# A gated recurrence whose level grams move only the right tokens

## The chip, the core and the metric

The program runs on one core of a Trainium2 chip. The metric is the device time of one execution in microseconds (us). Before the change three executions took 2542.69, 2543.23 and 2545.43 us; the median is 2543.23.

## The reference, cut to what matters

Two blocks follow each other on 512 tokens of width 1024. The last layer mixes the tokens by a gated recurrence with eight heads of 128 key and 128 value channels; the change lies in it alone.

```python
def step(state, chunk):
    qc, kc, gc, vc = chunk
    G = jnp.cumsum(gc, axis=2)
    inter = jnp.einsum('bhtd,bhde->bhte', qc * jnp.exp(G), state)
    diff = G[:, :, :, None, :] - G[:, :, None, :, :]
    decay = jnp.exp(jnp.where(causal[:, :, None], diff, -jnp.inf))
    A = jnp.einsum('bhtd,bhsd,bhtsd->bhts', qc, kc, decay)
    intra = jnp.einsum('bhts,bhse->bhte', A, vc)
    ...
```

A[t, s] is the sum over channels d of q[t, d] k[s, d] exp(G[t, d] - G[s, d]) for s <= t. The decay differs by channel, so A isn't one matrix product.

## The kernel before, in words

The kernel is one program for five engines with semaphores written by hand. `stage_hgrn` (L2361 to L2796) is the recurrence. It works on tiles of 128 tokens (TT = 4 tiles) and eight heads (GH); P is 128, SEQ 512. Channels lie on partitions and tokens along the row.

**How A is made.** The causal triangle of a tile is cut into levels: at level lev, with m = 2^lev, the tile is cut into blocks of 2m tokens, and the pairs (s in the left half, t in the right half of the same block) belong to that level. Seven levels (m = 1 to 64) and the diagonal give all pairs. With a middle token per block the exponent splits in two parts that are both at most zero: `diff` (L2687) makes mid - G for the left halves (L2698) and G - mid for the right halves (L2699), each one VectorE operation over 256 tokens; `decay` (L2486) takes the exponential on ScalarE, 512 elements; `mult` (L2701) multiplies the left halves by k (L2713) and the right halves by q (L2714) into one buffer X of 512 tokens. `gram` (L2578) multiplies X by itself, tile by tile, on TensorE: 128 weight columns (all tokens of the tile), 128 moving columns, in float32, which is two instruction pairs (weight load, matmul) a tile, eight a gram. The results go to PSUM bank 4 or 5 by turns. `keep` (L2716) brings them to AT: the diagonal (lev -1) by a product with the identity (L2724), each level by a predicated copy of 128 x 512 under a mask (L2727). `gram` waits for the keep of two grams before, since it reuses that bank. So a head has eight grams and eight keeps; the diagonal's gram multiplies k and q as they are.

**What runs beside it.** TensorE projects the next heads' forget, query, gate and value columns (`half`, L2537: 12 products of 512 moving columns each, L292 to L294), and each engine has a slot for each level (`pe_slot` L2608, `act_slot` L2492, `dve_slot` L2730) in which that other work is placed by hand. `dve_slot` begins with the product of the next level and the difference three levels ahead and ends with the keep of its own level. Between stand, by slot: the low halves of the weights for the projections (`low`, L2434), which wait for the high halves that ScalarE makes (L260); the scan that sums log f (L2676), which waits for four sigmoids and a logarithm on ScalarE (`sigmoids`, L2461, with a table load on either side, L2468 and L2472; L2474 is the logarithm); k, q and gate (L2679, L2682, L2685); the state (L2738, L2746, L2781, L2784) and the output (L2753, L2759, L2768, L2790). In slot 2 TensorE turns three tiles of decayed k (L2624), ScalarE copies them (L2521, slot 3), and in slot 4 TensorE multiplies them with the values (L2634). The output products of the head before (`out`, L2597 and L2598) stand on TensorE in slot 0, behind the first two grams and half a projection.

The order of each engine's work is fixed by the program; no planner is involved. The queues of DMAs (SP's for weights, ScalarE's for the masks, L2440) aren't reordered.

## Time and profile before

| | |
|---|---|
| median of three executions | 2543.23 us |
| the profiled execution | 2549.52 us, its span 2547.7 us |
| mean granted TensorE clock of the profiled execution | 0.985 |
| TensorE busy with matmuls, share of the span | 95% |
| VectorE, ScalarE, GpSimd | 41%, 32%, 31% |
| the recurrence, first keep of head 0 to the next stage's first matmul | 1813.39 to 2068.77 us |

The span runs from the first to the last instruction of one execution, taken by the profiler; matmul ends are modelled. Start times are microseconds from the span's start. A head is told by three marks: G is the start of its first gram, K of its first keep (L2724), P of L2634. Heads are numbered 0 to 7.

### The profile page before, as it was taken

The numbers are of one execution on the slowest core, as the hardware profiler recorded it, in microseconds if no ns is written. First come the engines' busy times: TensorE is split into PE (matmuls) and PEld (weight loads), VectorE is DVE, ScalarE is ACT, GpSimd is POOL, SyncE is SP. The second block draws the span as 40 slices with busy tenths as digits, with TensorE's granted clock in tenths as the row PEclk, the third lists the DMA queues.
The fourth block names the chain that finished last, engine by engine and source line by source line (L and its number), as shares of the span: only waits on it lengthen the run. The fifth ranks groups of instructions, "written<-read, shape, count | busy, mean of one in ns | idle before, by whom it ended". The sixth has DMA issues, their size and how long they took to land.

```text
span 2547.7 us, 42527 instructions
## 1 busy us (share of the span) xinstructions
PE 2411.7 (95%) x17888; PEld 1953.2 (77%) x17888; DVE 1051.2 (41%) x1634; ACT 811.0 (32%) x1198; POOL 782.4 (31%) x386
## 2 busy tenths in 40 slices
PE   6998988879999999999999999999999989999999
PEld 5656777778878888884578888887888768888887
DVE  3554466653343222054544223042677745222023
ACT  3212434423232222222433222122455523222222
POOL 2122222233443444441024444442000023444443
PEclk9999999999999999999999999999999989999999
DMA  6112200012333333341022333332222122333322
GB/s 179 45 33 69 67 4 4 4 48 73 99 108 92 99 91 115 99 140 40 1 67 86 96 99 98 108 108 86 75 59 67 59 74 70 96 99 99 108 91 91
DMA packets 259275, 200.21 MB, mean 79 GB/s; under 512 B 13702, under 2 KB 239725, under 8 KB 258736
## 3 DMA queue, kind: packets, MB, share of 16 engines
q1 hardware_dynamic: 248272, 183.39, 23.8%
q10 hardware_dynamic: 10848, 14.54, 1.8%
q8 instruction: 123, 2.02, 0.3%
q14 instruction: 32, 0.26, 0.0%
HBM read 195.80 MB, written 2.10 MB: 78 GB/s over the span
## 4 chain that ended last, share of the span: by engine, by line
PE 83%; DVE 9%; ACT 4%; issue 2%; PEld 1%; POOL 1%; ACTq 0%; DMA 0%; DVEq 0%; PEldq 0%
PE psum_banks L292 22%; PE psum_banks L294 22%; PE psum_banks L293 22%; PE psum_banks L2024 2%; PE psum_banks L1040 2%; PE psum_banks L483 1%; PE psum_banks L2583 1%; PE psum_banks L2049 1%; PE psum_banks L1781 1%; PE psum_banks L908 1%; PE psum_banks L2048 1%; DVE rwkv_buffer L1264 1%; PE psum_banks L490 1%; PE psum_banks L1022 1%; PE psum_banks L2064 1%
## 5 line engine op out<-in xcount | busy, mean ns | idle before, releaser
L271 POOL TENSOR_TENSOR weights_lo<-weight_ring,weights_hi 128x1024 fp32r<-128x1024 f32 x262 | 627.5, 2396 | 1356.5 <-ACT weights_hi L260 1314.2
L292 PE MATMUL psum_banks<-x_by_channel_hi,weights_hi 128*128 128x512 f32 (+1 forms) x1696 | 655.8, 387 | 9.9 <-DVE weights_lo L2434 5.9
L294 PE MATMUL psum_banks<-x_by_channel_hi,weights_lo 128*128 128x512 f32 (+1 forms) x1696 | 648.3, 382 | 0.0
L293 PE MATMUL psum_banks<-x_by_channel_lo,weights_hi 128*128 128x512 f32 (+1 forms) x1696 | 648.1, 382 | 0.0
L260 ACT ACTIVATE weights_hi<-weight_ring 128x1024 fp32r<-128x1024 f32 x264 | 279.6, 1059 | 965.1 <-PE psum_banks L294 956.0
L292 PEld LDWEIGHTS psum_banks<-x_by_channel_hi,weights_hi 128*128 128x128 f32 x1696 | 320.0, 189 | 78.1 <-issue 14.7
L294 PEld LDWEIGHTS psum_banks<-x_by_channel_hi,weights_lo 128*128 128x128 f32 x1696 | 319.8, 189 | 62.5
L293 PEld LDWEIGHTS psum_banks<-x_by_channel_lo,weights_hi 128*128 128x128 f32 x1696 | 320.1, 189 | 59.9 <-issue 0.2
L1874 DVE TENSOR_TENSOR hidden_lo<-ffn_buffer,hidden_hi 128x512 f32 (+1 forms) x66 | 122.5, 1857 | 413.6 <-ACT hidden_hi L1837 413.6
L292 PE MATMUL psum_banks<-weights_hi,hidden_hi 128*128 128x512 f32 x480 | 187.2, 390 | 0.8 <-issue 0.8
L1740 DVE SCALAR_TENSOR_TENSOR psum_banks<-x_by_token,psum_banks 128x1024 f32<-128x1024 f32 x24 | 29.4, 1224 | 382.1 <-PE psum_banks L294 382.1
L294 PE MATMUL psum_banks<-weights_hi,hidden_lo 128*128 128x512 f32 x480 | 186.9, 389 | 0.0
L293 PE MATMUL psum_banks<-weights_lo,hidden_hi 128*128 128x512 f32 x480 | 186.8, 389 | 0.0
L1331 POOL TENSOR_TENSOR rwkv_buffer<-rwkv_buffer,rwkv_table_buffer 128x256 f32<-128x256 f32 x80 | 60.5, 790 | 178.6 <-DVE rwkv_buffer L1268 158.0
L292 PEld LDWEIGHTS psum_banks<-weights_hi,hidden_hi 128*128 128x128 f32 x480 | 90.1, 188 | 21.0 <-issue 1.9
L294 PEld LDWEIGHTS psum_banks<-weights_hi,hidden_lo 128*128 128x128 f32 x480 | 90.1, 188 | 18.9
L293 PEld LDWEIGHTS psum_banks<-weights_lo,hidden_hi 128*128 128x128 f32 x480 | 90.1, 188 | 18.8
L2490 ACT ACTIVATE hgrn_buffer<-hgrn_buffer 128x512 f32<-128x512 f32 x56 | 35.3, 630 | 117.4 <-DVE hgrn_buffer L2699 117.3
L2583 PE MATMUL psum_banks<-hgrn_buffer 128*128 128x128 f32 x448 | 61.3, 281 | 5.0 <-DVE hgrn_buffer L2714 4.5
L1869 DVE TENSOR_TENSOR ffn_buffer<-ffn_buffer,psum_banks 128x512 f32<-128x512 f32 x66 | 44.6, 676 | 51.0 <-ACT ffn_buffer L1847 51.0
L2583 PEld LDWEIGHTS psum_banks<-hgrn_buffer 128*128 128x128 f32 x448 | 58.1, 196 | 8.5 <-DVE hgrn_buffer L2714 5.6
L1040 PE MATMUL psum_banks<-rwkv_buffer,rwkv_buffer 64*64 64x64 f32 x2304 | 59.6, 220 | 3.6 <-ACT rwkv_buffer L827 1.7
(423 smaller groups left out, 3563.1 us busy)
## 6 DMA issues: line engine op xcount, KB each, us to landing
weight_ring<-in_ffn_w_in SPq DMA_DIRECT2D x88, 512.0 KB, 3.8
weight_ring<-in_ffn_w_down SPq DMA_DIRECT2D x66, 512.0 KB, 3.5
weight_ring<-in_w_in SPq DMA_DIRECT2D x43, 512.0 KB, 4.0
weight_ring<-in_hgrn_w_in SPq DMA_DIRECT2D x32, 512.0 KB, 4.0
weight_ring<-in_ffn_w_gate SPq DMA_DIRECT2D x22, 512.0 KB, 3.8
weight_ring<-in_ffn_w_up SPq DMA_DIRECT2D x22, 512.0 KB, 3.8
weight_ring<-in_ple_w_gate SPq DMA_DIRECT2D x16, 512.0 KB, 3.4
weight_ring<-in_w_o SPq DMA_DIRECT2D x8, 512.0 KB, 3.6
```

Source lines behind the costliest of these rows:

```text
L260: nc.scalar.activation(whi[:, at % SPLITS, :], ring[:, at % SLOTS, :], ACT.Copy).then_inc(hi_done, 1)
L271: nc.gpsimd.tensor_tensor(wlo[:, j % SPLITS, :], ring[:, j % SLOTS, :], whi[:, j % SPLITS, :].bitcast(F32), ALU.subtract).then_inc(lo_done, 1)
L292: nc.tensor.matmul(bank, lh, rh, start=first, stop=False)
L293: nc.tensor.matmul(bank, lh, rl, start=False, stop=False)
L294: return nc.tensor.matmul(bank, ll, rh, start=False, stop=last)
L1040: last = mm(PS[hf_(h) if to == "T" else b, 2 * d + (p if to == "T" else 1 - p), hf_(tt if to == "T" else TT + tt)], lhs[b, d, unit(tt, p), ...
L1331: nc.gpsimd.tensor_tensor(LTm[:, n % 2, q], LT[:, q // 2, TT * (q % 2):TT * (q % 2) + TT, :], spread(levels[:, 2 * lev + q // 2, :], 4), A ...
L1869: v.tensor_tensor(pr[:, h, :], sg[:, h, :], PS[:, bank(i, 2 * h), :], ALU.mult).then_inc(prod, 1)
L1874: v.tensor_tensor(tile_of(hT[1], n), hv[:, h, :], tile_of(hT[0], n).bitcast(F32), ALU.subtract).then_inc(hid, 1)
L2024: last = nc.tensor.matmul(PS[:, m % 4, :], lhs, rhs, start=(k == 0), stop=(k == 1))
L2490: nc.scalar.activation(E[:, n % 3, :], E[:, n % 3, :], ACT.Exp).then_inc(e_done, 1)
L2583: last = nc.tensor.matmul(PS[:, 4 + g % 2, ts_], lhs[:, ts_], rhs[:, ts_], start=True, stop=True)
```

## The change

The levels move half the tokens. Only the right tokens of each block are the columns of A that a level fills, so `gram` now takes the whole tile as weights and only the right tokens as moving columns: 64 instead of 128, read out of X in runs of m. The masks get that shape too (128 x 256 over the four tiles), and `keep` copies 256 elements instead of 512, to every right column of AT. At level 6 the right tokens of a tile are one half and the left the other, so no mask is left and a plain copy of 64 partitions does it.

The diagonal and level 0 become one product. With m = 1 the left factor of level 0 is exp(0) = 1, so its weights are k itself, as for the diagonal. The right factor x0 = q exp(G_t - G_(t-1)) for the odd tokens is laid behind q in a buffer of 192 columns a tile (`qx`), and one gram with 192 moving columns gives both. Level 0 needs one difference, one product and an exponential of 256 elements only. Its results lie in both banks 4 and 5, two tiles in each; the waits on `lev_kept` follow: the first gram waits for all keeps of the head before, and level 1's gram for level 0's keep.

The last levels use narrower weights: the rightmost m tokens are nobody's left half, so levels 4, 5 and 6 load 112, 96 and 64 weight columns.

```diff
-            q, k, G, gate, AT = T2(), T2(), T2(), T2(), T2()
+            k, G, gate, AT = T2(), T2(), T2(), T2()
+            qx = a(2, TT, P + P // 2)
+            q, x0 = qx[:, :, :, 0:P], qx[:, :, :, P:]
...
-                    nc.scalar.activation(E[:, n % 3, :], E[:, n % 3, :], ACT.Exp).then_inc(e_done, 1)
+                    z = E[:, n % 3, :] if n % LEVELS else E[:, n % 3, 0:HALF_SEQ]
+                    nc.scalar.activation(z, z, ACT.Exp).then_inc(e_done, 1)
...
+            def left_rows(m):
+                return P - m if m >= 16 else P
...
-            def gram(e, g, lhs, rhs):
-                wait(e, lev_kept, g - 1)
+            def first_bank(tt):
+                at = tt % 2 * (P + P // 2)
+                return PS[:, 4 + tt // 2, at:at + P + P // 2]
+
+            def gram(e, h, lev):
+                z, n, m = h % 2, h * LEVELS + lev, 1 << lev
+                e.wait_ge(x_done, n + 1)
+                wait(e, lev_kept, KEPT * h + (max(lev, 2) if lev else 0))
                 for tt in range(TT):
                     ts_ = slice(tt * P, (tt + 1) * P)
-                    last = nc.tensor.matmul(PS[:, 4 + g % 2, ts_], lhs[:, ts_], rhs[:, ts_], start=True, stop=True)
+                    if lev:
+                        X_ = Xx[:, n % 2, ts_]
+                        right = X_.rearrange("p (b s c) -> p b s c", s=2, c=m)[:, :, 1, :]
+                        rows = left_rows(m)
+                        last = nc.tensor.matmul(PS[0:rows, 4 + n % 2, tt * P // 2:(tt + 1) * P // 2], X_[:, 0:rows], right, start=True,
+                                                stop=True)
+                    else:
+                        last = nc.tensor.matmul(first_bank(tt), k[:, z, ts_], qx[:, z, tt, :], start=True, stop=True)
                 last.then_inc(lev_mm, 1)
...
             def pe_slot(e, h, lev):
-                z, n = h % 2, h * LEVELS + lev
                 if lev == 0:
                     e.wait_ge(q_ready, h + 1)
                     e.wait_ge(k_ready, h + 1)
-                    gram(e, h * NL, k[:, z, :], q[:, z, :])
-                e.wait_ge(x_done, n + 1)
-                gram(e, gram_no(n), Xx[:, n % 2, :], Xx[:, n % 2, :])
+                gram(e, h, lev)
...
+                if m == 1:
+                    v.tensor_tensor(E[:, n % 3, 0:HALF_SEQ].rearrange("p (b c) -> p b c", c=1), gr, gl, ALU.subtract).then_inc(d_done, 1)
+                    return
...
+                if m == 1:
+                    v.tensor_tensor(x0[:, z], right_of(q[:, z], 1).rearrange("p t b c -> p t (b c)"),
+                                    E[:, n % 3, 0:HALF_SEQ].rearrange("p (t b) -> p t b", t=TT), ALU.mult).then_inc(x_done, 1)
+                    return
...
             def keep(e, h, lev):
...
+                elif lev == 0:
+                    odd = at.rearrange("p (u t b s) -> p u t b s", u=2, t=2, s=2)[:, :, :, :, 1]
+                    ins = v.copy_predicated(odd, levels[:, 0, :].rearrange("p (u t b) -> p u t b", u=2, t=2), first[:, :, :, P:])
                 else:
-                    m = levels[:, lev, :].rearrange("p (o c) -> p o c", o=1).broadcast_to([P, TT, P])
-                    ins = v.copy_predicated(at3, m, src)
+                    rows = left_rows(m)
+                    right = at[0:rows].rearrange("p (b s c) -> p b s c", s=2, c=m)[:, :, 1, :]
+                    src = PS[0:rows, 4 + n % 2, 0:HALF_SEQ].rearrange("p (b c) -> p b c", c=m)
+                    if lev == LEVELS - 1:
+                        ins = v.tensor_copy(right, src)
+                    else:
+                        ins = v.copy_predicated(right, levels[0:rows, lev, :].rearrange("p (b c) -> p b c", c=m), src)
                 ins.then_inc(lev_kept, 1)
```

The mask table has six rows of 256 for seven of 128, and the last use of q, in the state's part, reads the buffer with its new pitch.

## Rows read from the trace of the kernel before

**Rows 1.** The page: shares of the chain that ended last, by engine.
```profile
PE 83%; DVE 9%; ACT 4%; issue 2%; PEld 1%; POOL 1%; ACTq 0%; DMA 0%; DVEq 0%; PEldq 0%
```
**Rows 2.** Windows from K to K: length, busy time (instructions) by engine, clock, DMA.
```profile
1912.75:1946.34 33.59, 32.86 (x193) 28.58 (x192) 26.38 (x57) 17.58 (x35) 0.00 (x0) 1.00 0.22 64
...
2013.51:2044.80 31.29, 24.98 (x141) 21.69 (x140) 26.61 (x54) 16.62 (x34) 4.74 (x2) 0.87 0.16 51
```
**Rows 3.** Waits in head 3, 1912.75 to 1946.34: total us, times, longest.
```profile
ACT hgrn_buffer L2490 <- DVE hgrn_buffer L2699: 19.3, 7, 3.5
DVE weights_lo L2434 <- ACT weights_hi L260: 3.3, 2, 1.6
DVE hgrn_buffer L2676 <- ACT hgrn_buffer L2474: 2.6, 1, 2.6
DVE hgrn_buffer L2759 <- ACT hgrn_buffer L2514: 1.1, 1, 1.1
```
**Rows 4.** Timeline of VectorE in head 3: start, length, line, operation, shapes.
```profile
1914.49 0.42 DVE L2714 TENSOR_TENSOR hgrn_buffer<-hgrn_buffer,hgrn_buffer 128x256 f32<-128x256 f32 x1
1914.83 0.42 DVE L2698 TENSOR_TENSOR hgrn_buffer<-hgrn_buffer 128x256 f32<-128x256 f32 x1
...
1943.91 0.73 DVE L2727 COPY_PREDICATED hgrn_buffer<-hgrn_buffer,psum_banks 128x512 f32<-128x512 uint32 x1
```
**Rows 5.** Timeline of TensorE in head 3.
```profile
1910.44 1.05 PE L2583 MATMUL psum_banks<-hgrn_buffer,hgrn_buffer 128*128 128x128 f32 x8
...
1928.23 1.06 PE L2583 MATMUL psum_banks<-hgrn_buffer 128*128 128x128 f32 x8
1930.02 0.94 PE L2634 MATMUL psum_banks<-hgrn_buffer,hgrn_buffer 128*128 128x128 f32 x6 [0.73 <-ACT hgrn_buffer L2521]
...
1944.04 1.05 PE L2583 MATMUL psum_banks<-hgrn_buffer,hgrn_buffer 128*128 128x128 f32 x8
```
**Rows 6.** Timelines of weight loads (PEld) and of matmuls in two earlier stages.
```profile
342.11 0.56 PEld L1040 LDWEIGHTS psum_banks<-rwkv_buffer,rwkv_buffer 64*64 64x64 f32 x32
...
343.17 0.43 PEld L1040 LDWEIGHTS psum_banks<-rwkv_buffer,rwkv_buffer 64*64 64x64 f32 x11
343.66 0.97 PEld L913 LDWEIGHTS psum_banks<-half_ones,rwkv_buffer 128*128 128x128 f32 x8
...
1176.69 7.03 PE L2024 MATMUL psum_banks<-mla_buffer,mla_buffer 128*128 128x512 f32 x16
```
**Rows 7.** Groups by line and form, whole span: count, busy us, mean ns, idle before.
```profile
L1040 PEld LDWEIGHTS psum_banks<-rwkv_buffer,rwkv_buffer 64*64 64x64 f32 x2304 | 55.8, 135 | 7.0 <-issue 3.5 <-ACT rwkv_buffer L827 3.1
...
L913 PEld LDWEIGHTS psum_banks<-half_ones,rwkv_buffer 128*128 128x128 f32 x64 | 7.7, 191 | 4.0 <-ACT rwkv_buffer L871 2.8 <-ACT rwkv_buffer L898 0.8
```
**Rows 8.** The same for predicated copies, and L2699 by its line (min/median/max ns).
```profile
L2727 DVE COPY_PREDICATED hgrn_buffer<-hgrn_buffer,psum_banks 128x512 f32<-128x512 uint32 x56 | 40.7, 726 | 1.0 <-PE psum_banks L2583 0.4
L1265 DVE COPY_PREDICATED rwkv_buffer<-rwkv_table_buffer,psum_banks 128x256 f32<-128x256 uint32 x16 | 6.9, 432 | 0.0
...
L2699 DVE TENSOR_TENSOR hgrn_buffer<-hgrn_buffer x56: 412/420/431, 1801.7 to 2054.8; 128x256 f32<-128x256 f32 x56
```
**Rows 9.** Timelines at the start of the stage.
```profile
1806.31 0.47 PE L292 MATMUL psum_banks<-x_by_channel_hi,weights_hi 128*128 128x512 f32 x1 [0.62 <-DVE weights_lo L2434]
...
1813.39 0.69 DVE L2724 TENSOR_TENSOR hgrn_buffer<-psum_banks,ident 128x512 f32<-128x512 f32 x1 [3.47 <-PE psum_banks L2583]
...
1830.37 0.94 PE L2634 MATMUL psum_banks<-hgrn_buffer,hgrn_buffer 128*128 128x128 f32 x6 [1.24 <-ACT hgrn_buffer L2521]
```
**Rows 10.** Timelines at its end, and the next stage's first matmuls.
```profile
2035.21 2.14 DVE L2713 TENSOR_TENSOR hgrn_buffer<-hgrn_buffer,hgrn_buffer 128x256 f32<-128x256 f32 x1
...
2040.70 2.05 PE L2583 MATMUL psum_banks<-hgrn_buffer,hgrn_buffer 128*128 128x128 f32 x8 [0.89 <-DVE hgrn_buffer L2727]
...
2069.79 0.63 PE L294 MATMUL psum_banks<-weights_hi,hgrn_out_lo 128*128 128x512 f32 x1
...
2074.48 0.39 PE L293 MATMUL psum_banks<-weights_lo,hgrn_out_hi 128*128 128x512 f32 x1
```

More of the change, by code:

```diff
@@ L115, in shape_constants @@
     lv = []
-    for m in (1, 2, 4, 8, 16, 32, 64):
+    for m in (1, 2, 4, 8, 16, 32):
         blk, left = i // (2 * m), (i // m) % 2 == 0
-        lv.append((blk[:, None] == blk[None, :]) & left[:, None] & ~left[None, :])
+        right = np.tile((np.arange(P // 2) // m)[None, :], (1, TT))
+        lv.append((blk[:, None] == right) & left[:, None])
     c["gl_level"] = np.stack(lv).astype(np.uint32)
@@ L2363, in stage_hgrn @@
             oT = a.split("hgrn_out", GH, SEQ)
-            levels = a(LEVELS, P).bitcast(U32)
+            levels = a(LEVELS - 1, TT * P // 2).bitcast(U32)
             restart = a(SEQ)
@@ L2399, in stage_hgrn @@
             w = tiles_of(t["hgrn_w_in_2"][0])
-            NL = LEVELS + 1
+            KEPT = LEVELS + 1
             NG = GH * LEVELS
+            HALF_SEQ = SEQ // 2
             COLS = (D, 0, 3 * D, 2 * D)
@@ L2413, in chunk_of, with blocks, right_of @@
                 return CHUNKS + j if h == GH and j <= Q_ else CHUNKS + SPLITS
-            def gram_no(n):
-                return (n // LEVELS) * NL + n % LEVELS + 1
+            def blocks(z, m):
+                return z.rearrange("p (t b s c) -> p t b s c", t=TT, s=2, c=m)
+            def right_of(z, m):
+                return z.rearrange("p t (b s c) -> p t b s c", s=2, c=m)[:, :, :, 1, :]
+            def left_rows(m):
+                return P - m if m >= 16 else P
             def sp(e):
@@ L2589, in out @@
                 mm = nc.tensor.matmul
-                e.wait_ge(lev_kept, (h + 1) * NL)
+                e.wait_ge(lev_kept, (h + 1) * KEPT)
                 e.wait_ge(state_step, upto(STATE, h, "end"))
@@ L2681, in channels @@
                         e.wait_ge(g_sig, 4 * h + 3)
-                        v.tensor_tensor(q[:, z, :], sg[:, 0, :], PS[:, Q_, :], ALU.mult).then_inc(q_ready, 1)
+                        v.tensor_tensor(q[:, z], t3(sg[:, 0, :]), t3(PS[:, Q_, :]), ALU.mult).then_inc(q_ready, 1)
                     else:
@@ L2713, in mult @@
-                v.tensor_tensor(xv[:, :, 0, :], blk(k[:, z, :])[:, :, 0, :], ev[:, :, 0, :], ALU.mult)
-                v.tensor_tensor(xv[:, :, 1, :], blk(q[:, z, :])[:, :, 1, :], ev[:, :, 1, :], ALU.mult).then_inc(x_done, 1)
-            def keep(e, h, lev):
-                v, g = nc.vector, h * NL + lev + 1
-                e.wait_ge(lev_mm, g + 1)
-                wait(e, lev_kept, g)
-                src, at3 = t3(PS[:, 4 + g % 2, :]), t3(AT[:, h % 2, :])
-                if lev < 0:
-                    m = ident[:, :].rearrange("p (o c) -> p o c", o=1).broadcast_to([P, TT, P])
-                    ins = v.tensor_tensor(at3, src, m, ALU.mult)
-                else:
-                    m = levels[:, lev, :].rearrange("p (o c) -> p o c", o=1).broadcast_to([P, TT, P])
-                    ins = v.copy_predicated(at3, m, src)
+                if m == 1:
+                    v.tensor_tensor(x0[:, z], right_of(q[:, z], 1).rearrange("p t b c -> p t (b c)"),
+                                    E[:, n % 3, 0:HALF_SEQ].rearrange("p (t b) -> p t b", t=TT), ALU.mult).then_inc(x_done, 1)
+                    return
@@ new lines, in mult @@
+                xv, ev, kv = blocks(Xx[:, n % 2, :], m), blocks(E[:, n % 3, :], m), blocks(k[:, z, :], m)
+                v.tensor_tensor(xv[:, :, :, 0, :], kv[:, :, :, 0, :], ev[:, :, :, 0, :], ALU.mult)
+                v.tensor_tensor(xv[:, :, :, 1, :], right_of(q[:, z], m), ev[:, :, :, 1, :], ALU.mult).then_inc(x_done, 1)
+            def keep(e, h, lev):
+                v, n, m = nc.vector, h * LEVELS + max(lev, 0), 1 << max(lev, 0)
+                e.wait_ge(lev_mm, n + 1)
+                wait(e, lev_kept, KEPT * h + lev + 1)
+                at = AT[:, h % 2, :]
+                first = PS[:, 4:6, 0:2 * (P + P // 2)].rearrange("p b (t c) -> p b t c", t=2)
+                pairs = lambda z_: z_.rearrange("p (b t) c -> p b t c", b=2)
+                if lev < 0:
+                    eye = ident[:, :].rearrange("p (u o c) -> p u o c", u=1, o=1).broadcast_to([P, 2, 2, P])
+                    ins = v.tensor_tensor(pairs(t3(at)), first[:, :, :, 0:P], eye, ALU.mult)
+                elif lev == 0:
+                    odd = at.rearrange("p (u t b s) -> p u t b s", u=2, t=2, s=2)[:, :, :, :, 1]
+                    ins = v.copy_predicated(odd, levels[:, 0, :].rearrange("p (u t b) -> p u t b", u=2, t=2), first[:, :, :, P:])
+                else:
+                    rows = left_rows(m)
[5 more added lines that the diff above has]
+                        ins = v.copy_predicated(right, levels[0:rows, lev, :].rearrange("p (b c) -> p b c", c=m), src)
@@ L2749, in dve_slot @@
                         e.wait_ge(qg_step, upto(QG, h, "ends"))
-                        v.tensor_tensor(qG[:, z], qG[:, z], t3(q[:, z, :])[:, 1:, :], ALU.mult).then_inc(qg_step, 1)
+                        v.tensor_tensor(qG[:, z], qG[:, z], q[:, z, 1:, :], ALU.mult).then_inc(qg_step, 1)
                     if h:
```

4 lines of the change are left out of this document (1 added, 3 removed).

## The prediction

> **What bounds the kernel now.** I read the profile in four steps. First the chain that ended last: TensorE holds 83% of it, VectorE 9% and ScalarE 4% [rows 1]. That sum covers stages with different limits, and the change touches one of them, so the second view is the windows of the recurrence stage, cut at the start of each head's first keep (`keep` of the diagonal, L2724) [rows 2]. Four heads in a row (heads 2 to 5) last 33.58 to 33.59 us; one stands in the rows, head 3. It has TensorE busy for 32.86 us of 33.59, VectorE for 26.38 and ScalarE for 17.58. TensorE seems to be the bound. Third, the waits inside that head [rows 3]: TensorE waits 0.73 us once, at L2634, for ScalarE (L2521) [rows 5]. VectorE waits only for ScalarE: 3.3 us for the high halves of weights (L260), 2.6 us for the logarithm (L2474), 1.1 us for L2514. It never waits for TensorE. ScalarE waits only for VectorE (L2699). So VectorE and ScalarE hold each other in a loop that TensorE doesn't enter: VectorE works or waits for ScalarE all of 33.59 us, and TensorE, which would be done sooner, waits for that loop. The period of a head is the VectorE/ScalarE loop, with TensorE less than a microsecond behind it. That is what the reader should take from rows 2 and 3 together: both resources have to get cheaper, and the slower one of the two new loops is the new period.
>
> Fourth, the timeline gives the marks of the head [rows 4, 5]. G, its first gram, starts at 1910.44; K, the first keep, at 1912.75 (the window's edge); P, L2634, at 1930.02; the next G at 1944.04; the last keep of the head starts at 1943.91 and takes 0.73, so ends at 1944.64; the next K is at 1946.34, the window's other edge. Hence G to P 19.58, of which TensorE would need 1928.23 + 8 x 0.111 - 1910.44 = 18.68; K to P 17.27; P to G 14.02; P to the end of the last keep 14.62; and from there to the next K 1.70, five VectorE operations that need nothing of TensorE.
>
> **TensorE's terms.** One product of the program is two instruction pairs, load and matmul (8 pairs for four tiles) [rows 5]. What does a pair cost when the columns that move are halved? L913 loads 128 weight columns and moves 2: eight loads take 0.97 us from first start to last end, one takes 0.19 [rows 6, 7], so (0.97 - 0.19)/7 = 0.111 us each. The grams with 128 moving columns go at the same rate: eight in 1.05 with some 0.27 for the last, (1.05 - 0.27)/7 = 0.111 [rows 5]. So a gram is bound by loading its weights as much as by its columns, and levels 1 to 3 (128 weight columns, 64 moving) gain nothing. With 64 weight columns and four tiles in turn, L1040 makes 32 loads in 0.56 with one at 0.135: 7 rounds in some 0.41, 0.058 per load of a tile [rows 6, 7]. A straight line between 64 and 128 gives 0.098 for 112 columns and 0.085 for 96. Sixteen moves of 512 columns at L2024 take 7.03, at most 0.44 each and about 0.43 without the last one's tail, so 192 columns take 0.162 [rows 6].
> - First gram: 16 x 0.111 = 1.78 becomes 8 x 0.162 = 1.30: 0.48 saved, before P.
> - Level 4 (112 columns): 8 x 0.013 = 0.11 saved, before P. Level 5 (96): 8 x 0.026 = 0.21, after P. Level 6 (64): 8 x 0.053 = 0.42, after P.
> - Going from 64-column weights to 128 and back has a price. The last load of L1040 starts at 343.17 + 0.43 - 0.135 = 343.46, its matmul some 0.05 behind it, and L913's first load comes at 343.66: 0.15 after that matmul, where in the grams each load starts with the matmul ahead of it [rows 6, 7]. The bounds for a gram are 0 (only the order of waits is seen there) and 0.5; I take twice this gap, 0.32, nearest to the row. Level 6 then saves 0.10.
>
> The page TensorEngine Tiling (Array Packing) of the Trainium skill, section Key Properties, says that changing the tiling mode drains TensorE. The gap above agrees with it. Without a drain this gram would save 0.42 and a head 0.32 more, some 2 us in all; a drain as in the row makes the narrowest weights nearly worthless.
>
> **VectorE's terms.** The full predicated copy (512 elements) takes 726 ns, one of 256 elements 432 ns in the rwkv stage (L1265) [rows 8]: each of seven keeps saves 0.29. The last is a plain copy of 256 on 64 partitions; I price it like the others. Bounds: 0 (if the step in the output costs what the masked half did) to 0.30. Level 0 has one difference and one product fewer, each 0.42 long and started 0.34 apart [rows 4]: 0.33 each. Its exponential on ScalarE halves, but nothing waits for that one. The larger mask (0.79 MB for 0.46) is loaded at the stage's start and first used 40 us later; cost nothing, and at most about 1 us if weights were late behind it.
>
> Where these lie: K to P runs through keeps 0 and 1 (VectorE, then L260, L2434, L2514, the sigmoids, L2474, L2521), so 17.27 - 0.59 = 16.68. Keep 2 lies beside the 2.6 us wait for the logarithm and gives nothing. P to the end of the last keep holds keeps 3 to 6, the difference and the product: 14.62 - 1.18 - 0.67 = 12.77.
>
> **The new waits.** The first gram fills both banks, so it waits for all keeps of the head before; behind it on TensorE stand the next head's projection half and the output products. It also waits for level 0's product, long done. The first keep waits for the whole first gram: 7 x 0.162 + 0.33 + 0.05 = 1.52 after G. Level 1's gram waits for keep 0, some 3 us ahead of it.
>
> **The sum for a steady head.** P comes 18.68 - 0.59 = 18.09 after G by TensorE, or 1.52 + 16.68 = 18.20 by the loop. P to the next G: TensorE 14.02 - 0.21 - 0.10 = 13.71; the last keep ends at 12.77, so the new wait costs nothing (0.9 us of cover; gone, it would cost TensorE each us beyond). The next K: 12.77 + 1.70 = 14.47 by VectorE, 13.71 + 1.52 = 15.23 by the gram. Period 18.20 + 13.71 = 31.91 instead of 33.6; TensorE alone 31.80, VectorE alone 31.15. TensorE becomes the bound.
> - Start: TensorE waits for L2434 at 1806.31, behind level 0's difference: 0.33 saved [rows 9].
> - Head 0: K, 1813.39, waits for the gram, and P is 1830.37, behind ScalarE as in head 3 [rows 9]. K comes 1.52 after G instead of 7 x 0.111 + 0.28 + 0.05 = 1.10; 0.59 + 0.31 - 0.42 = 0.48 saved.
> - Head 1, in which TensorE doesn't wait: G to P 18.68 becomes 18.20, and 0.31: 0.79.
> - Heads 2 to 5: 4 x (33.59 - 31.91) = 6.7.
> - Head 6 from G to P: 19.58 - 18.20 = 1.38.
> - P to K of head 7, 31.29 - 17.27 = 14.02 [rows 2]: there VectorE bounds, and TensorE, after pauses, has fallen to 1.2 GHz (2.05 us for a gram that takes 1.05 elsewhere) [rows 10]. Saved 0.3 + 0.3 + 0.33 + 0.3, and about 0.33 more where L2713 stood 2.14 us while GpSimd worked: 1.56. The first gram at half clock takes 7 x 0.32 + 0.45 = 2.7 where 1.70 of other work covers it: 1.0 lost. Net 0.5.
> - Head 7, K to the end, is VectorE's: seven keeps, 2.07.
>
> Together 0.33 + 0.48 + 0.79 + 6.7 + 1.38 + 0.5 + 2.07 = 12.25. The profiled span 2547.7 would become 2535.4. The profiled execution took 2549.52, 6.3 above the median of 2543.23; I take the same saving off the median: 2531.0.
>
> **Rivals.** (a) The saved elements don't shorten the keeps: VectorE's loop then sets the period. P comes 1.52 + 17.27 = 18.79 after G, the last keep ends 13.95 later and now holds up the next gram: 32.8 a head. 0.33 + 4 x 0.8 + about 0.2 in the other heads (the later K eats their gain) gives 3.7, so 2539.5. For it: the output is now written with a step. Against it: the 432 ns row, and differences, which step by two elements at level 0, last 0.42 at all levels (56 of them, 412 to 431 ns) [rows 8]. (b) Slower: the moving columns of levels 1 to 6 are read with steps, runs as short as two elements. If such a stream needed four times its time, 64 columns would take 0.213 and a head 24 x 0.102 + 8 x (0.115 + 0.128 + 0.155) = 5.6 more; period 37.5, 5.1 and 4.8 lost in heads 0 and 1, 4 x 3.9 after, the rest about even: 25 us slower, 2568. It decides from 33.59 - 31.91 = 1.7 us a head, 0.035 for each of 48 pairs, that is from 0.147 a pair. Against it: L2024 moves blocks of 128 out of a wider row at full rate [rows 6]; no row has runs of two. (c) The clock at the end: 13 matmuls of the next stage, from 2068.77 on, run at 1.2 GHz after TensorE's pauses, 0.63 long and 0.43 apart where others are 0.39 and 0.23 [rows 10]. If the shorter end spares them, 2.6 us more: with no drain and a gram at full clock as well, 2.6 + 2 + 1 off, 2525.5. (d) The change doesn't do what it says: the narrow forms are loaded at full width; 0.4 a head back, 2533.5, inside my range.
>
> **How the numbers follow.** Forecast 0.71, (d) 0.02, (c) 0.09, (a) 0.13, (b) 0.05. 0.2% (5.1 us) is about what a measurement of this kernel tells from no change. Faster: forecast, (d) and (c), 0.82; same: (a), 0.13; slower: (b), 0.05. The range goes from (c) to 2537.5, which takes in (d) and half of the saving of the keeps; (a) and (b), 0.18, are left out. Predicted 2531.0.
>
> **What would show it.** G to G of heads 2 to 5 near 31.9; TensorE's wait at L2634 under 0.3; keeps at 0.43; eight pairs in 0.89 at levels 1 to 3, 0.78, 0.68 and 0.46 at 4 to 6, with a gap ahead of and behind the last; the first keep waiting for TensorE, and the first gram not for the keep, except in head 7. A period of 32.8 means (a), one above 33.6 (b); keeps at 0.43 with an unchanged period would mean that the loop was read wrongly.

## The result, and the profile after

The median goes from 2544.62 us (14 runs) to 2538.02 (14 runs): ratio 0.9976, 95% interval 0.9969 to 0.9984, 6.6 us less. Forecast were 2531.0 and a range of 2525.5 to 2537.5. The sign was right, the size was half of what was forecast, and the time lies 0.5 above the range. That half microsecond is the base's: I took 12.25 off a median of three runs, 2543.23; with more runs before stands at 2544.62 (the median hardly feels the one execution of the 14 that took 5242.81), 1.4 higher, and at 2545.0 to 2547.4 in later sessions. The small saving isn't the base's: 6.6 for 12.25.

One number looks like a full hit and is none. The profiled span fell from 2547.7 to 2535.4, 12.3 us, where I had 2535.4. Windows cut at the first keep of the stage (K of head 0), before, then after (length; busy us and instructions of PE, PEld, DVE, ACT, POOL; clock; DMA share; GB/s):
```profile
0.00:1813.39 1813.39, 1705.24 (x14334) 1356.70 (x14335) 718.05 (x1072) 555.18 (x793) 581.84 (x302) 0.98 0.26 77
1813.39:2547.70 734.31, 706.42 (x3556) 596.47 (x3554) 333.14 (x563) 255.79 (x406) 200.51 (x84) 0.99 0.27 82
```
```profile
0.00:1807.42 1807.42, 1702.58 (x14333) 1355.61 (x14334) 717.37 (x1069) 555.29 (x794) 581.40 (x302) 0.99 0.26 78
1807.42:2535.40 727.98, 700.13 (x3492) 588.65 (x3490) 317.32 (x549) 253.74 (x405) 200.62 (x84) 0.98 0.27 83
```
Six of the twelve microseconds lie ahead of the first keep, where the change owns at most a third of one. From the first keep to the end, 734.31 became 727.98. From here on I use this stretch (called **the rest**): it is 6.2 shorter on the mean of two profiles of before (734.2), close to the 6.6 of the medians. The forecast for it was 12.25, less 0.33 for the start, plus 0.42 since the first keep itself comes later: 12.3. So 6.1 us are missing, and the experiments had to find them.

The chain of the page, and the windows and waits that answer to [rows 1 to 3]; head 3 is now 1904.34 to 1936.80:
```profile
PE 81%; DVE 9%; ACT 4%; issue 3%; PEld 1%; POOL 1%; ACTq 0%; DMA 0%; DVEq 0%; PEldq 0%
```
```profile
1904.34:1936.80 32.46, 31.92 (x185) 27.31 (x184) 24.27 (x54) 17.36 (x35) 0.00 (x0) 1.00 0.23 66
2001.67:2032.54 30.87, 23.22 (x137) 20.35 (x136) 24.74 (x51) 16.73 (x34) 4.94 (x2) 0.86 0.15 51
```
```profile
DVE weights_lo L2445 <- ACT weights_hi L261: 3.3, 2, 1.6
DVE hgrn_buffer L2699 <- ACT hgrn_buffer L2485: 2.9, 1, 2.9
DVE hgrn_buffer L2755 <- issue: 1.4, 2, 0.7
DVE hgrn_buffer L2798 <- ACT hgrn_buffer L2526: 1.1, 1, 1.1
...
PE psum_banks L2657 <- ACT hgrn_buffer L2533: 0.5, 1, 0.5
```
The period is 32.45 and not 31.91. The first keep (L2755) now waits 0.7. The profile names no releaser, but the keep starts 0.10 behind the first gram's end (1902.78 + 1.46, below). The line counts the wait twice, as the next head's begins inside the window. TensorE still waits 0.54 at P, now L2657, where the forecast left 0.1. So the loop through VectorE and ScalarE still seems to be the bound; keeps_behind will show it. The timeline of TensorE, answering to [rows 5], has its own terms close to the forecast:
```profile
1902.78 1.46 PE L2609 MATMUL psum_banks<-hgrn_buffer,hgrn_buffer 128*128 128x192 f32 x8
...
1908.39 1.00 PE L2606 MATMUL psum_banks<-hgrn_buffer 128*128 128x64 f32 x8
1909.21 0.47 PE L293 MATMUL psum_banks<-x_by_channel_hi,weights_hi 128*128 128x512 f32 x1
...
1921.50 0.94 PE L2657 MATMUL psum_banks<-hgrn_buffer,hgrn_buffer 128*128 128x128 f32 x6 [0.54 <-ACT hgrn_buffer L2533]
...
1925.04 0.81 PE L2606 MATMUL psum_banks<-hgrn_buffer 128*96 128x64 f32 x8
1925.66 0.48 PE L293 MATMUL psum_banks<-x_by_channel_hi,weights_hi 128*128 128x512 f32 x1
...
1931.46 0.39 PE L295 MATMUL psum_banks<-x_by_channel_hi,weights_lo 128*128 128x512 f32 x1
1931.78 0.68 PE L2606 MATMUL psum_banks<-hgrn_buffer 128*64 128x64 f32 x8
1932.39 0.50 PE L293 MATMUL psum_banks<-x_by_channel_hi,weights_hi 128*128 128x512 f32 x1
...
1935.24 1.46 PE L2609 MATMUL psum_banks<-hgrn_buffer,hgrn_buffer 128*128 128x192 f32 x8
```
G to K is 1.56 (forecast 1.52), and P to the next G 13.74 (13.71). What failed is K to P: 1904.34 to 1921.50 is 17.16, before it was 17.27, and the forecast had 16.68. The keeps, by line and form (count, busy us, mean ns), answering to [rows 8], show why:
```profile
L2766 DVE COPY_PREDICATED hgrn_buffer<-hgrn_buffer,psum_banks 128x256 f32<-128x256 uint32 x24 | 12.5, 522 | 0.0
...
L2758 DVE COPY_PREDICATED hgrn_buffer<-hgrn_buffer,psum_banks 128x256 f32<-128x256 uint32 x8 | 5.9, 737 | 0.8
...
L2766 DVE COPY_PREDICATED hgrn_buffer<-hgrn_buffer,psum_banks 112x256 f32<-112x256 uint32 x8 | 3.5, 438 | 0.0
L2766 DVE COPY_PREDICATED hgrn_buffer<-hgrn_buffer,psum_banks 96x256 f32<-96x256 uint32 x8 | 3.5, 436 | 0.2 <-PE psum_banks L2606 0.2
L2764 DVE COPY hgrn_buffer<-psum_banks 64x256 f32<-64x256 f32 x8 | 3.3, 410 | 0.0
```
Level 0's keep (L2758) has 256 elements and takes 737 ns, as long as the 512 elements before. The mean of 522 over 24 hides two kinds of the same shape; the timeline of head 3 parts them into level 1, 2 and 3:
```profile
1911.12 0.73 DVE L2766 COPY_PREDICATED hgrn_buffer<-hgrn_buffer,psum_banks 128x256 f32<-128x256 uint32 x1
...
1914.81 0.43 DVE L2766 COPY_PREDICATED hgrn_buffer<-hgrn_buffer,psum_banks 128x256 f32<-128x256 uint32 x1
...
1921.73 0.40 DVE L2766 COPY_PREDICATED hgrn_buffer<-hgrn_buffer,psum_banks 128x256 f32<-128x256 uint32 x1
```
Levels 2 to 6 got the forecast length; levels 0 and 1 kept their full one, and these two are the ones on the way from K to P. What VectorE does next starts 0.54 behind the start of keep 0 (1905.13 to 1905.67), where it was 0.63 before and 0.34 is what a keep of 0.43 gives: each of the two saved some 0.1 and not 0.29.

The other loss is at the end. Windows of head 7 (K to the last keep's end) and of the 14 us behind it, before and then after:
```profile
2044.80:2061.24 16.44, 11.08 (x78) 9.84 (x76) 14.54 (x35) 5.34 (x18) 0.00 (x0) 0.93 0.01 1
2061.24:2075.00 13.76, 8.71 (x34) 6.95 (x35) 2.31 (x5) 2.18 (x11) 0.00 (x0) 0.75 0.24 77
```
```profile
2032.54:2048.01 15.47, 12.14 (x75) 11.03 (x74) 13.26 (x34) 4.23 (x15) 0.00 (x0) 0.72 0.01 2
2048.01:2062.00 13.99, 8.94 (x31) 7.39 (x32) 2.31 (x5) 2.18 (x11) 0.00 (x0) 0.64 0.23 73
```
The granted clock of head 7 is 0.72 where it was 0.93: TensorE, which stood at 1.2 GHz ahead of head 7 in both kernels, fell to it a second time, from 2041.0 to 2051.2. In the repeat of before (the first experiment) head 7 stands at 0.84, so some of this happens without the change. The part behind the last keep got 0.95 longer (486.46 to 487.41), though nothing in it was changed. From K of head 7 to the end the two kernels take 502.90 and 502.88, where the forecast had 2.07 saved. Head 7's last output products, first before, then, with the first gram of the head and two of its waits, after:
```profile
2061.62 0.39 PE L2597 MATMUL psum_banks<-hgrn_buffer,hgrn_buffer 128*128 128x128 f32 x2
...
2062.07 0.39 PE L2597 MATMUL psum_banks<-hgrn_buffer,hgrn_buffer 128*128 128x128 f32 x2
```
```profile
2029.55 2.90 PE L2609 MATMUL psum_banks<-hgrn_buffer,hgrn_buffer 128*128 128x192 f32 x8 [3.47 <-DVE hgrn_buffer L2764]
...
2038.47 1.10 PE L2606 MATMUL psum_banks<-hgrn_buffer 128*128 128x64 f32 x8 [1.52 <-DVE hgrn_buffer L2743]
...
2040.93 1.11 PE L2631 MATMUL psum_banks<-ident,hgrn_buffer 128*128 128x128 f32 x4 [1.36 <-DVE hgrn_buffer L2798]
...
2048.66 0.64 PE L2623 MATMUL psum_banks<-hgrn_buffer,hgrn_buffer 128*128 128x128 f32 x2
2049.09 0.64 PE L2624 MATMUL psum_banks<-hgrn_buffer,hgrn_buffer 128*128 128x128 f32 x2
```
Before, two steps from line to line took 0.45; now one takes 0.43. The next stage's first products do gain: 10 of them are slow and not 13.

### The profile page after: what moved, and what is told of

The parts are those of the page before. It is cut to its first block, busy times and chain, and to the rows that moved or that the text cites. A ratio compares the mean times of both kernels' runs of the same rounds, so it can differ in the third digit from the quotient of the medians.

```text
span 2535.4 us, 42383 instructions
## 1 busy us (share of the span) xinstructions
PE 2402.7 (95%) x17824; PEld 1944.3 (77%) x17824; DVE 1034.7 (41%) x1618; ACT 809.0 (32%) x1198; POOL 782.0 (31%) x386
## 4 chain that ended last, share of the span: by engine, by line
PE 81%; DVE 9%; ACT 4%; issue 3%; PEld 1%; POOL 1%; ACTq 0%; DMA 0%; DVEq 0%; PEldq 0%
PE psum_banks L293 22%; PE psum_banks L295 22%; PE psum_banks L294 22%; PE psum_banks L2025 2%; PE psum_banks L1041 2%; PE psum_banks L484 1%; PE psum_banks L2050 1%; PE psum_banks L1782 1%; PE psum_banks L909 1%; PE psum_banks L2049 1%; DVE rwkv_buffer L1265 1%; PE psum_banks L491 1%; PE psum_banks L2065 1%; PE psum_banks L1023 1%; ACT weights_hi L261 1%
## 5 line engine op out<-in xcount | busy, mean ns | idle before, releaser
L2502 ACT ACTIVATE hgrn_buffer<-hgrn_buffer 128x512 f32<-128x512 f32 (+1 forms) x56 | 33.5, 598 | 113.2 <-DVE hgrn_buffer L2725 100.8
L1870 DVE TENSOR_TENSOR ffn_buffer<-ffn_buffer,psum_banks 128x512 f32<-128x512 f32 x66 | 44.6, 676 | 51.0 <-ACT ffn_buffer L1848 51.0
L1669 POOL TENSOR_TENSOR held_weights_lo<-weight_ring,held_weights_hi 128x1024 fp32r<-128x1024 f32 x12 | 28.7, 2414 | 107.9 <-ACT held_weights_hi L1661 107.9
L1873 DVE TENSOR_TENSOR ffn_buffer<-ffn_buffer,psum_banks 128x512 f32<-128x512 f32 x66 | 45.4, 688 | 39.4 <-PE psum_banks L295 38.8
```

The lines of the kernel that those rows point to most:

```text
L1870: v.tensor_tensor(pr[:, h, :], sg[:, h, :], PS[:, bank(i, 2 * h), :], ALU.mult).then_inc(prod, 1)
L1873: v.tensor_tensor(hv[:, h, :], pr[:, h, :], PS[:, bank(i, 2 * h + 1), :], ALU.mult).then_inc(hid_f, 1)
L2502: nc.scalar.activation(z, z, ACT.Exp).then_inc(e_done, 1)
```

## The experiments

"The rest" is read in each profile between its first keep and its end; the ratios are against before, run on the same chip at the same time.

**Before once more.** No edit.

> The kernel before, unchanged. In the two profiles the first keep of the recurrence stage starts at 1813.39 before and at 1807.42 after, 5.97 us apart, of which the change owns at most the 0.33 of level 0's difference; from there to the end the profiles are 6.3 apart (734.3 and 728.0). Theory: the profiled execution of before was late by some 5.6 us ahead of the stage for reasons outside the change, so that the forecast of a 12.25 us shorter span came true for a wrong reason. It expects the first keep at 1808 to 1810 in this profile, the stage unchanged (33.6 us a head, 247.9 from the first keep to the last keep's end), and a span of some 2542. Rival: the change also shortens the time ahead of the stage, for instance by the layout of the arrays; then this profile has the first keep at 1813 again.

2545.01 us, ratio 1.0001 (0.9992 to 1.001). First keep at 1808.98, rest 734.04:
```profile
1808.98:2543.02 734.04, 707.10 (x3556) 597.36 (x3554) 333.16 (x563) 255.75 (x406) 200.50 (x84) 0.98 0.26 82
```
The stage repeats within 0.3 us; what lies ahead of it doesn't. In the profiles of kernels that don't move the first keep it starts between 1807.4 and 1813.4, with almost the same program up to there. A difference of two spans carries that spread of 6 us, as much as the whole effect. The theory holds, and the agreement of 2535.4 with 2535.4 is chance. What makes the time ahead of the stage vary stays open.

**Runs of four in the first two keeps.** The values go to wrong columns, in the same number. The edit at level 1, with the mask's shape to match; level 0 the same way:
```diff
-                    right = at[0:rows].rearrange("p (b s c) -> p b s c", s=2, c=m)[:, :, 1, :]
-                    src = PS[0:rows, 4 + n % 2, 0:HALF_SEQ].rearrange("p (b c) -> p b c", c=m)
+                    right = at[0:rows].rearrange("p (b s c) -> p b s c", s=2, c=max(m, 4))[:, :, 1, :]
+                    src = PS[0:rows, 4 + n % 2, 0:HALF_SEQ].rearrange("p (b c) -> p b c", c=max(m, 4))
```


> The kernel after, in which the keeps of levels 0 and 1 write their 256 values to runs of four columns (every second four) and not to runs of one and two; the values land in the wrong columns, nothing else is changed. In the profile of after these two take 0.74 and 0.73 us, those of levels 2 to 6 0.40 to 0.44. Theory (short runs in the output of the masked copy cost double): both take about 0.43, K to P of a steady head goes from 17.16 to 16.6, the period from 32.45 to 31.9, and the kernel is some 4.5 us faster than after (0.55 in each of 8 heads), about 11 faster than before, ratio near 0.9957. Rival (place, not pattern: something that runs beside them at the start of a head, or the banks of the first product, slows them): both stay above 0.7 and the period at 32.45.

**Plain copies in the first two keeps.** The masks are left out there, so the result is wrong here too.
```diff
-                    ins = v.copy_predicated(odd, levels[:, 0, :]..., first[:, :, :, P:])
+                    ins = v.tensor_copy(odd, first[:, :, :, P:])
...
-                    if lev == LEVELS - 1:
+                    if lev in (1, LEVELS - 1):
```


> The kernel after, in which the keeps of levels 0 and 1 are plain copies to the same columns (runs of one and of two); the masks are left out there, so values that the mask held back are written too. Theory A (it is the masked copy that pays for short runs): both take 0.41, like the unmasked copy of level 6, and the period goes to 31.9, some 4.5 us faster than after. Theory B (any write of VectorE with such runs pays): both stay above 0.7, the period at 32.45. Against B: the differences of levels 1 and 2 write runs of two and four in 0.42.

2535.65 us, 0.9961 (0.9948 to 0.9975), and 2533.25, 0.9958 (0.9944 to 0.9971). In both the period is 32.00, K to P 16.72, and the rest 724.4: 3.6 less than after. Level 0's keep, by form, in the first kernel and levels 0 and 1 in the second:
```profile
L2759 DVE COPY_PREDICATED hgrn_buffer<-hgrn_buffer,psum_banks 128x256 f32<-128x256 uint32 x8 | 3.5, 433 | 0.8
```
```profile
L2758 DVE COPY hgrn_buffer<-psum_banks 128x256 f32<-128x256 f32 x8 | 3.4, 426 | 0.8
L2764 DVE COPY hgrn_buffer<-psum_banks 128x256 f32<-128x256 f32 x8 | 3.4, 420 | 0.0
```
Same place, same banks, same number of elements: 0.43 masked with runs of four, 0.43 and 0.42 unmasked with runs of one and two, 0.74 and 0.73 only where both come together. It is the masked copy whose output has short runs. The gain of 3.6 is under the 4.5 that I expected, since a keep's neighbour starts before it ends: it comes 0.54 behind the start of a long keep and 0.34 behind that of a short one, so the head gives 0.45 back and not 0.55. And K to P as short as forecast leaves a period of 32.00, not TensorE's own (31.69, below): TensorE's weight load at P still waits 0.2 for ScalarE.

**The first gram apart again.**
```diff
+                    gram(e, h, -1)
                 gram(e, h, lev)
...
+                    if lev < 0:
+                        last = nc.tensor.matmul(PS[:, 4 + g % 2, ts_], k[:, z, ts_], q[:, z, tt, :], ...)
```


> The kernel after, but the diagonal and level 0 are two products in two banks again (128 and 64 moving columns), so that the first keep waits for the diagonal's alone and a gram waits for the keep two grams back. Theory (the period is the loop first gram, first keep, ..., P): the first keep comes 1.1 after G and not 1.56, TensorE spends 0.32 more (1.78 for 1.46), so P comes 18.18 + 0.32 = 18.5 after G where it is 18.72; 0.2 a head saved over six heads, and some 0.9 in front of head 7, where the merged product runs at half clock, 2.90 long with 3.47 of waiting ahead of it; together about 2 us faster than after. Rival (TensorE is the bound, as forecast): each head gets 0.3 longer, 2 us slower than after.

2535.74 us, 0.9964 (0.9952 to 0.9976); rest 724.3, 3.7 less than after; since the first keep comes 0.4 sooner behind its gram, 4.1 from the first gram to the end, where 2 were expected. G to P is 18.51 in every head, as worked out, and the period 32.18; the five steady heads give 1.3 of the 4.1 and head 0 gives 0.4. From head 6's first gram to head 7's first keep it is 1.8, mostly because that keep no longer stands behind a merged product at half clock. From there to the last keep's end 0.4 is lost, and the part behind it is 1.1 shorter (486.3 for 487.4), with a granted clock of 0.76 in its first 14 us for 0.64: that much of the gain is the clock's and not the loop's. The merged product saves TensorE time where TensorE isn't the bound, and delays the loop that is. My new wait, "the first keep waits for the whole first gram", was priced right (1.56 for 1.52) but not recognised as a loss.

**Full weights at levels 4 to 6.**
```diff
-                        rows = left_rows(m)
+                        rows = P
```


> The kernel after, but levels 4 to 6 load all 128 weight columns again (the products write rows that the keeps don't read). Start to start, the grams of levels 1 to 3 take 0.81 to 0.84 in the profile of after, level 5 0.62, level 6 0.70 with its gaps. Theory (the narrow loads save what the forecast said): level 5 goes back to 0.81, level 6 to 0.81, level 4's 0.1 is lost in the wait at P; P to the next G goes from 13.73 to 14.03, the period from 32.45 to 32.75, some 2 us slower than after, most of it from level 5. Rival (the drain around the 64-column weights eats it all, or the narrow forms are loaded at full width): the period stays within 0.1 of 32.45 and the time is after's.

2542.65 us, 0.9992 (0.9983 to 1.0001); rest 733.4. P to the next G is 14.02 for 13.73 and the period 32.72, as expected, so the narrow loads are worth 0.28 a head. The total is 4.6 above after by the medians and not 2; in this profile TensorE stood at half clock for 3.4 us in head 0 (that head took 33.88 for 32.02) and for 24 us from head 7 on. Whether the wider loads brought that on or this execution did isn't separated, so only the period is used.

**Keeps behind the products.** In the order of VectorE alone:
```diff
+                if lev in (1, 2) and h < GH:
+                    if lev == 1:
+                        wait(e, o_done, h - 1)
+                        keep(e, h, -1)
+                    keep(e, h, lev - 1)
...
-                if h < GH:
+                if h < GH and lev >= 2:
                     keep(e, h, lev)
```


> The kernel after, with three keeps put later in VectorE's order and nothing else: the keeps of the diagonal and of level 0 stand behind the products and differences of slot 1, just ahead of the wait of 1.6 us for ScalarE's high halves (L261), and the keep of level 1 behind those of slot 2, ahead of the wait of 1.1 us for L2526. Theory (the period is set by VectorE's way from the first gram to P, in which ScalarE waits for differences that stand behind the keeps): the 1.33 and 0.51 us of these keeps move into waits, the wait of 0.54 at P is gone, TensorE bounds: 18.18 + 13.73 = 31.9 a head for 32.45, G to G; 3.3 us less over six heads, up to 4.5 with heads 0 and 7. Rival A: the logarithm was the later end (ScalarE's sigmoids wait for the product of G_ on TensorE), and the period stays above 32.2. Rival B: TensorE's grams now wait for the later keeps, and the period grows.

> The kernel before with the same three keeps moved. There TensorE waits 0.73 to 0.9 at P in heads 2 to 5. Theory: these waits go, the period goes from 33.58 to 32.7 to 32.8, TensorE's own time, some 4 us less in all with head 7's; and the change, measured on top of the moved keeps, would be worth TensorE's terms alone, some 0.85 a head. Rival (TensorE's time there is longer than the view says): the period stays above 33.2.

On after: 2532.01 us, 0.9947 (0.9933 to 0.996), rest 719.4, period 31.69. On before: 2537.24, 0.9971 (0.9962 to 0.998), rest 725.5, period 32.59. The rest flatters both, as the first keep itself now comes 1.4 and 2.3 later behind its gram; from the first gram to the end it is 722.3 for 729.5 of after, 7.2 less, and 728.9 for 735.3 of before, 6.4 less. That is more than I expected on either. On after, steady heads are 0.2 shorter than the 31.9 worked out, and head 0, where TensorE waits 2.1 at P in after, gives 1.7. TensorE waits for nothing in a steady head of either. One head each, after and then before, from first keep to first keep:
```profile
1907.79:1939.49 31.70, 31.70 (x184) 27.25 (x183) 24.64 (x55) 17.52 (x34) 0.00 (x0) 1.00 0.23 67
```
```profile
1905.99:1938.58 32.59, 32.59 (x192) 28.52 (x191) 26.79 (x57) 17.73 (x34) 0.00 (x0) 1.00 0.23 65
```
That the order of three keeps alone takes 0.76 and 1.0 off a head, with TensorE's work unchanged, shows directly that the loop, and not TensorE, was the bound of both kernels. And with TensorE as the bound, the change is worth 0.90 a head, the sum of its terms on TensorE (0.59 + 0.31 in the forecast).

**Keeping the clock.** Products that nobody reads, in TensorE's waits of heads 6 and 7 and behind them, 54 on after and 44 on before by the instructions of the profiles (3546 for 3492, 3600 for 3556); where the expectations say 49 and 41, they are miscounted. The edit on after, cut:
```diff
+            def fill(e, n):
+                e.wait_ge(g_sig, 4 * (GH - 1) + 2)
+                for _ in range(n):
+                    nc.tensor.matmul(PS[:, F_, :], xhi[:, 0, 0:P], xhi[:, 0, :], start=True, stop=True)
...
+            FILL = {(GH - 2, 6): 7, (GH - 1, 0): 14, (GH - 1, 3): 5}
```


> The kernel after with 49 products of 512 columns added that nobody reads, where TensorE waits in heads 6 and 7 and ahead of the next stage (5 and 7 in head 6, 14 ahead of head 7's first gram, 5 and 5 in head 7, 10 and 8 at its end), about as long as the waits. In the profile of after the granted clock is at half (1.2 GHz) from 2023.9 to 2034.2, from 2041.0 to 2051.2 and from 2054.5 to 2061.3; before had no second stretch. Theory (the change gives some of its gain back because TensorE, waiting more, loses its clock in head 7): the clock stays at full, head 7's first gram takes 1.46 and not 2.90 and its first keep comes up to 1.4 earlier, the last output products 1.5 shorter, the first products of the next stage 1.3 to 2.6 shorter: 4 to 5 us less than after, ratio near 0.996. Rival: the added products stand in the way as much as they give, or the clock falls elsewhere instead; then the time is after's within 1 us.

> The kernel before with the same kind of added products as in filled (41 of 512 columns, fewer ahead of head 7's first gram, where before waits less), so that TensorE keeps its clock from head 6 to the next stage. From the first keep of the stage to the end of the run, which is free of what happens ahead of the stage, the profiles have 734.3 and 734.0 for before, 728.0 for after, 722.5 for after with the added products. Theory (the change gives back gain through the clock: after has two stretches at half clock in heads 6 and 7, before has one): before gets 3.5 to 4 back where after got 5.5, so some 730.3 here, and the change is worth 7.5 to 8 with the clock held and 6.2 without. Rival (the clock takes as much from before): 728.8 here, and nothing is given back.

On after: 2531.83 us, 0.9951 (0.9938 to 0.9965), rest 722.5. On before: 2543.0, 0.9993 (0.9984 to 1.0002), rest 731.7. Head 7 and what follows it in filled:
```profile
2036.71:2051.61 14.90, 11.17 (x85) 9.23 (x83) 13.00 (x35) 5.28 (x18) 0.00 (x0) 1.00 0.01 2
2051.61:2065.60 13.99, 13.11 (x64) 10.55 (x65) 2.31 (x4) 2.79 (x12) 0.00 (x0) 1.00 0.23 76
```
The clock stands at full, and after gets 5.5 us back, before 2.5, less than expected. With the clock held the change is worth 731.7 - 722.5 = 9.2, without 6.2: 3.0 us of its gain went back through the clock. The two stretches, before and then after with the added products:
```profile
1809.61:2541.30 731.69, 710.73 (x3600) 598.42 (x3598) 333.11 (x563) 255.67 (x406) 200.45 (x84) 1.00 0.27 82
```
```profile
1812.94:2535.40 722.46, 704.15 (x3546) 590.04 (x3544) 317.04 (x549) 253.70 (x405) 200.64 (x84) 1.00 0.27 83
```
The marks say where the 3.0 lie. The first keep of head 7 comes 1.63 behind its gram and not 2.99, 1.4; head 7 from K to its last keep's end takes 14.90 for 15.47, 0.6, where before has 16.4 either way; behind it after gets 3.6 back and before 2.6, 1.0. From the last keep's end on the two take 483.8 and 483.9, so nothing of the change itself is left there.

**Both causes removed.** The edits of keeps_runs4 and filled together.

> The edits of keeps_runs4 and of filled in one kernel (the keeps of levels 0 and 1 write runs of four, into the wrong columns; 49 products added that nobody reads). It closes the account: from the first keep to the end before took 734.2, after 728.0, after with runs of four 724.4 (3.6 less), after with the added products 722.5 (5.5 less). The forecast was 12.3 for this stretch, of which 6.2 came. Theory (the two causes are all that is missing, and independent): 718.9 here; against before with the clock held (731.7) the change without its two faults is then worth 12.8, where the forecast, without the 1.0 that it charged to the clock, had 13.3. Rival (they overlap, or a third cause is open): 720.5 or more.

2530.82 us, 0.9934 (0.9917 to 0.995; 4 runs); rest 719.0:
```profile
1811.96:2531.00 719.04, 704.09 (x3546) 590.11 (x3544) 313.50 (x549) 254.34 (x405) 200.62 (x84) 1.00 0.27 84
```
The two add up within 0.1 (728.0 less 3.6 and 5.5 is 718.9). Against before with the clock held the change is then worth 12.7, where the forecast without the 1.0 that it charged to the clock is 13.3.

**A faster kernel.** Keeps behind, clock kept (48 added products); and the same with 96 weight columns at level 6. What the second adds to the first:
```diff
-                        rows = left_rows(m)
+                        rows = max(left_rows(m), 96)
```


> The kernel after with both edits: the three keeps behind the products and the added products in heads 6 and 7. The one gave 8.6 from first keep to the end (728.0 to 719.4), though its own tail lost more clock (20 us in one stretch at half); the other gave 5.5. They touch different heads. Theory: they add up and the longer stretch is spared as well: 719.4 - 5.5 to 6.5, so 713 to 714, a median near 2526, ratio 0.9925. Rival (the added products keep VectorE's shorter last heads waiting): 716 or more.

> As behind_filled, but level 6 loads 96 weight columns like level 5 and not 64. In after level 5's gram takes 0.62 from its start to the next product's, level 6's 0.70 from where it could start (0.09 of it ahead of its first load). Theory (a 64-column load needs the array drained ahead of it and behind it, a 96-column one doesn't): level 6 takes 0.62, 0.08 less a head, the period 31.61 for 31.69; too small for the median, to be read in the profile. Rival: no gap is owed to the width, and 96 columns cost 8 x 0.013 more; the period is 31.8.

2524.58 us, 0.9922 (0.9909 to 0.9936), rest 713.1; and 2524.83, 0.9919 (0.9905 to 0.9932), rest 713.6. Both leave nothing out. Again the first keep comes 1.4 later behind its gram, which flatters the rest. By the medians they beat before by 0.8% and after by 0.5%; their difference can't be told. The period is 31.69 and 31.60. Level 6's gram in the second, between its neighbours:
```profile
1927.87 0.39 PE L295 MATMUL psum_banks<-x_by_channel_hi,weights_lo 128*128 128x512 f32 x1
1928.09 0.81 PE L2615 MATMUL psum_banks<-hgrn_buffer 128*96 128x64 f32 x8
1928.72 0.48 PE L293 MATMUL psum_banks<-x_by_channel_hi,weights_hi 128*128 128x512 f32 x1
```
0.63 from gram to product and no gap ahead, for 0.61 and a gap of 0.09 with 64 columns: the wider load is the cheaper one. The whole run doesn't show it: in this profile TensorE fell to half clock once in head 7 in spite of the added products, and head 7 took 13.56 from K for 12.60.

## Why the prediction was half right

- **The reading of the bound** (a loop of VectorE and ScalarE, TensorE just behind) holds, shown by keeps_behind on both kernels. "TensorE becomes the bound" was wrong, and not only because K to P failed to shrink: with K to P at 16.72 (keeps_runs4) the period is 32.00, and TensorE alone goes at 31.69 (keeps_behind). The forecast's own sum had the loop later too, 18.20 after G for TensorE's 18.09.
- **TensorE's terms** hold. G to K 1.56 for 1.52, P to G 13.74 for 13.71. What I charged for the drain, 0.32, is 0.24: level 6's gram takes 0.70 with its gaps, where the forecast without a drain had 0.46. The page TensorEngine Tiling (Array Packing) of the Trainium skill, section Key Properties, says that changing the tiling mode drains TensorE. The gap at 64 columns agrees with that and there is none at 96; that the gap is such a drain isn't shown.
- **The failed step** is "each of seven keeps saves 0.29". Five did; the two on the way from K to P kept their length (0.74 and 0.73) and saved some 0.1 each: 17.16 for 16.68, so the period came out at 32.45 for 31.91. That is rival (a), but for the two levels with the shortest runs alone. I had dismissed it with two rows that don't bear on it: a masked copy of 256 elements in another stage, L1265, which writes runs of 64, and differences with short steps, which carry no mask. Neither is a masked copy with short runs. The page Vector Engine (DVE) Microarchitecture Reference of the Trainium skill (5.2 Measured stream behaviour on trn2) says that a port goes at full rate only where its elements come in runs of two adjacent words or more, and is slower where it steps at every element. By that level 1's keep would be short; the trace disagrees (0.73 with runs of two, 0.43 with runs of four), and an unmasked copy with a step at every element paid nothing (0.43). The price: 3.6 us (keeps_runs4).
- **The term that was too small** is the clock. I charged 1.0 for the first gram of head 7 at half clock, and considered (c), that a shorter end spares the next stage. That gram cost 1.4; three products of the next stage were spared, but TensorE stood at 1.2 GHz once more, from the middle of head 7 into its output products. In all it cost 3.0, 2.0 beyond what was charged (filled against before_filled). That filling TensorE's waits keeps the clock is shown; that the change brought the second fall on by making these waits longer is argued, and the repeat of before had a short one too (0.84 in head 7).
- **Head 7 and the end**, 2.07 in the forecast, gave nothing: 1.0 up to the last keep, lost again behind it.
- **VectorE's time behind P** was right: P to the last keep's end 12.78 for 12.77, and the new wait of the first gram for the keeps of the head before cost nothing, except in head 7.
- **Rival (b)** is out: grams with stepped columns take 0.82 from start to next product at level 1, no more than the 0.89 forecast. **(d)** is out by wide_weights: loads of full width cost 0.28 a head.

The account of the rest: forecast 12.3, less 3.6 for the two keeps, less 2.0 for the clock, less some 0.5 (periods of 32.00 where 31.91 was forecast, and small terms), is 6.2. Half the saving of the keeps was the bound that I gave the range, and a loss through the clock wasn't in it. As a saving, 6.6 is still more than the 5.7 of its upper end: the time lies outside by the base of three runs, which was 1.4 low. Without that the keeps and the clock together would just have stayed inside, with the forecast half wrong all the same.

## What to carry over

Halving the elements of an instruction shortens it only if the change of its access pattern costs nothing: look for a row with the same operation and the same run length, not with one of the two. Work taken from an engine ahead of the point where it waits for a loop elsewhere buys only longer waits: TensorE's 0.90 a head counted in full only once the loop was out of the way. For TensorE such waits can cost its clock, and filling those at the stage's end gave 5.5 us back; here moving three small instructions behind what another engine waits for was worth nearly as much as the change itself (6.0 us by the medians for 6.6), and dead products in the waits 6.2. And compare two profiles from a mark at the start of the changed stage, not by their spans.

## What was not expected of the hardware

A masked copy of VectorE from PSUM to SBUF takes 0.74 us for 256 elements with output runs of one and 0.73 with runs of two, as long as one of 512 elements without gaps (0.73); with runs of four or more it takes 0.40 to 0.44. Other positions and shapes of the mask weren't tried. A plain copy takes 0.43 and 0.42 with runs of one and two. A gram that loads 64 weight columns took 0.70 with its gaps, one that loads 96 took 0.62 to 0.63. TensorE, after waits of 1.5 and 1.4 us in head 7, fell to 1.2 GHz for 10 us, and the output products in that stretch were 0.43 apart, line to line, instead of 0.22.
